# One layer of a hybrid convolution, attention and expert-retrieval model: a value tile in column halves, channel means of one chunk, expert weights behind their gelu, a closing norm by halves

### What does this kernel compute?

```python
p = h_lat @ w_in                       # 1024 -> 2*512 (conv) + 3*512 (q, k, v)
h = a * sigmoid(gate); h = depthwise_conv(h, width=31) + conv_b
mu = mean(h, channels); var = mean(square(h - mu), channels)
conv = silu((h - mu) * rsqrt(var + eps) * g + b)
att = softmax(q @ k.T * scale + bias) @ v      # 8 heads of 64, 576 window keys + 256 context keys
x = x + gt1 * rms_norm(concat(conv, att) @ w_out, g_post_mix)
# PEER: 8 heads x 16 of 16384 experts for each token
s = (h2 @ w_q) . sub_keys; idx, g = product_key_top16(s)
act = gelu(einsum("nd,nhkd->nhk", h2, u_emb[idx]))
f = einsum("nhk,nhkd->nd", g * act, v_emb[idx])
out = x + gt2 * rms_norm(f, g_post_ffn)
```

### What does the change do?

The last value tile (64 tokens, 512 columns) is computed as two halves of 256 columns, whose matmuls alternate and write PSUM partitions 0 to 63 and 64 to 127; the later transposes and products for its rows use the partitions of the head's half. VectorE sums the four channel chunks before each of the two channel means, and TensorE averages the one summed chunk. The weights of a batch of picks follow directly behind the product that completes the batch, and the last two picks are batches of one. The closing norm squares, multiplies and adds by column halves. The two hunks that only declare semaphores are left out.

```diff
...
@@ -450,8 +452,22 @@
         MODB = 8
 
         BATCH = 2
-        BATCHES = NPICK // BATCH
+        BATCHES = NPICK // BATCH + 1
+
+        def picks(b):
+
+            if b >= BATCHES - 2:
+                return range(NPICK - BATCHES + b, NPICK - BATCHES + b + 1)
+            return range(b * BATCH, (b + 1) * BATCH)
+
+        last_picks = {picks(b)[-1]: b for b in range(BATCHES)}
         PER_HEAD = TOPK // BATCH
+
+        V_HALF = D_NA // 2
+
+        def last_rows(u):
+
+            return slice(0, KEY_ROWS[-1]) if u < HEADS // 2 else slice(HD, HD + KEY_ROWS[-1])
 
         block = ctx.enter_context(nc.Block())
 
@@ -577,12 +593,10 @@
                     last = nc.tensor.matmul(out[0:w.shape[-1]], w, m, start=(i == 0), stop=(i == len(terms) - 1))
                 last.then_inc(piece_mm, 1)
 
-            def mean_of(source, c0, signal):
-
-                for c in range(CC):
-                    last = nc.tensor.matmul(bank(LN_BANK)[:, c0:c0 + OWN], mean_w[:], source[:, c, :], start=(c == 0),
-                                            stop=(c == CC - 1))
-                last.then_inc(signal, 1)
+            def mean_of(c0, signal):
+
+                nc.tensor.matmul(bank(LN_BANK)[:, c0:c0 + OWN], mean_w[:], conv_sq[:, 0, :], start=True,
+                                 stop=True).then_inc(signal, 1)
 
             def project(first, count, i, width):
 
@@ -607,6 +621,16 @@
                 project(number[("k", c, 0)], 2, i, KEY_HALF)
             def project_v(t):
                 cols = slice(t * P, t * P + KEY_ROWS[t])
+                if t == TT - 1:
+                    n = number[("v", t, 0)]
+                    wait_read(pe, last_in_bank(n))
+                    for i, (a, b, k) in enumerate([(a, b, k) for a, b in PARTS for k in range(KD)]):
+                        for side in range(2):
+                            last = nc.tensor.matmul(bank(bank_of[n])[HD * side:HD * side + HD, 0:V_HALF], hp[:, k, b, cols],
+                                                    wv_part[:, k, a, V_HALF * side:V_HALF * (side + 1)], start=(i == 0),
+                                                    stop=(i == len(PARTS) * KD - 1))
+                    last.then_inc(piece_mm, 1)
+                    return
                 make(number[("v", t, 0)], [(hp[:, k, b, cols], wv_part[:, k, a]) for a, b in PARTS for k in range(KD)])
 
             wait_split(pe, tiles.index(("v", KD // 2 - 1)))
@@ -616,11 +640,11 @@
                 wait_split(pe, i)
                 project(number[("q", t, OWN0)], 1, i, OWN)
                 if t == 1:
-                    pe.wait_ge(conv_done, CC)
-                    mean_of(conv, 0, mean_mm)
+                    pe.wait_ge(conv_summed, 1)
+                    mean_of(0, mean_mm)
                 if t == 3:
-                    pe.wait_ge(sq_done, 1)
-                    mean_of(conv_sq, OWN, var_mm)
+                    pe.wait_ge(conv_summed, 2)
+                    mean_of(OWN, var_mm)
 
 
             def wait_row_read(m):
@@ -669,9 +693,12 @@
                     pe.wait_ge(pT_act, u)
                     pe.wait_ge(pT_dve, u)
                 for b in range(TT):
-                    r = KEY_ROWS[b]
+                    first, r = b * P, KEY_ROWS[b]
+                    if b == TT - 1:
+                        r = last_rows(u).stop
+                        first = KEYS - r
                     last = nc.tensor.transpose(banks(PT_BANKS)[0:r, b * P:(b + 1) * P],
-                                               score[u % SCORES][:, b * P:b * P + r], ident[:])
+                                               score[u % SCORES][:, first:first + r], ident[:])
                 last.then_inc(prob_turned, 1)
 
             def outputs(g):
@@ -685,11 +712,12 @@
                     pe.wait_ge(att_done, g)
                 cols = slice((g % 2) * P, (g % 2 + 1) * P)
                 for b in range(TT):
-                    r = KEY_ROWS[b]
                     for j in range(2):
                         u = 2 * g + j
-                        last = nc.tensor.matmul(bank(O_BANK)[HD * j:HD * j + HD, cols], v_sb[0:r, b, u * HD:(u + 1) * HD],
-                                                probT[0:r, j, b * P:(b + 1) * P], start=(b == 0), stop=(b == TT - 1))
+                        rows = last_rows(u) if b == TT - 1 else slice(0, P)
+                        d0 = (u % (HEADS // 2) if b == TT - 1 else u) * HD
+                        last = nc.tensor.matmul(bank(O_BANK)[HD * j:HD * j + HD, cols], v_sb[rows, b, d0:d0 + HD],
+                                                probT[rows, j, b * P:(b + 1) * P], start=(b == 0), stop=(b == TT - 1))
                 last.then_inc(out_mm, 2)
 
 
@@ -775,8 +803,7 @@
                                      start=True, stop=True).then_inc(s_mm, 1)
 
             def add_rows(b):
-                for i in range(BATCH):
-                    n = b * BATCH + i
+                for n in picks(b):
                     pe.wait_ge(diag_done, n + 1)
                     pe.wait_ge(uv_in[n % PAIR_BUFS], 16 * (n // PAIR_BUFS + 1))
                     if n == 0:
@@ -786,6 +813,8 @@
                         last = nc.tensor.matmul(bank(F_BANKS + h), diag[n % DIAGS],
                                                 uv_buf[n % PAIR_BUFS][:, D + h * HALF:D + (h + 1) * HALF], start=(n == 0),
                                                 stop=(n == NPICK - 1))
+                        if n == NPICK - 1 and h == 0:
+                            last.then_inc(f_half, 1)
                     last.then_inc(f_mm, 1)
 
 
@@ -870,9 +899,10 @@
                     nc.scalar.copy(k_sb[:, c, c0:c0 + width], src).then_inc(act_read, 1)
                 elif kind == "q":
                     nc.scalar.activation(q[:, c, :], src, ACT.Copy, scale=HD ** -0.5).then_inc(act_read, 1)
+                elif c == TT - 1:
+                    nc.scalar.copy(v_sb[:, c, 0:V_HALF], src[:, 0:V_HALF]).then_inc(act_read, 1)
                 else:
-                    r = KEY_ROWS[c]
-                    nc.scalar.copy(v_sb[0:r, c, :], src[0:r]).then_inc(act_read, 1)
+                    nc.scalar.copy(v_sb[:, c, :], src).then_inc(act_read, 1)
 
             def square_conv():
                 act.wait_ge(centred, 1)
@@ -980,15 +1010,15 @@
 
             def diagonals(b):
                 act.wait_ge(weight_done, b + 1)
-                for n in range(b * BATCH, (b + 1) * BATCH):
+                for n in picks(b):
                     if n >= DIAGS:
                         act.wait_ge(f_mm, n - DIAGS + 1)
                     nc.scalar.activation(diag[n % DIAGS], ident[:], ACT.Copy,
                                          scale=weight[:, n:n + 1]).then_inc(diag_done, 1)
 
             def gelus(b):
-                cols = slice(b * BATCH, (b + 1) * BATCH)
-                act.wait_ge(dot_done, (b + 1) * BATCH)
+                cols = slice(picks(b)[0], picks(b)[-1] + 1)
+                act.wait_ge(dot_done, picks(b)[-1] + 1)
                 nc.scalar.activation(gelu[:, cols], dots[:, cols], ACT.Gelu_apprx_tanh).then_inc(gelu_done, 1)
 
             copy_queries(0)
@@ -1014,10 +1044,14 @@
                 gelus(b)
             diagonals(BATCHES - 1)
             nc.scalar.activation(spare[:, 2:3], eps[:], ACT.Sqrt)
+            act.wait_ge(f_half, 1)
+            nc.scalar.activation(prod[:, 0:HALF], bank(F_BANKS), ACT.Square, accum_out=ssq[:, TT + 2:TT + 3]).then_inc(f_ssq, 1)
             act.wait_ge(f_mm, NPICK)
-            nc.scalar.activation(prod, banks(F_BANKS), ACT.Square, accum_out=ssq[:, TT + 2:TT + 3]).then_inc(f_ssq, 1)
+            nc.scalar.activation(prod[:, HALF:], bank(F_BANKS + 1), ACT.Square, accum_out=y_rest[:, 0:1]).then_inc(f_ssq, 1)
+            act.wait_ge(f_ssq, 2)
             act.wait_ge(f_ms, 1)
-            nc.scalar.activation(std[:, TT + 2:TT + 3], std[:, TT + 2:TT + 3], ACT.Sqrt).then_inc(f_std, 1)
+            nc.scalar.activation(std[:, TT + 2:TT + 3], y_rest[:, 0:1], ACT.Sqrt, bias=y_rest[:, 1:2],
+                                 scale=1.0 / D).then_inc(f_std, 1)
 
 
         @block.gpsimd
@@ -1142,6 +1176,13 @@
                         made[i] = c.up(ins)
                 if tap in LO_AT_TAP:
                     split_weights(LO_AT_TAP[tap])
+            def channel_sum(source):
+
+                c.then_wait(v, nc.vector.tensor_tensor(conv_sq[:, 0:2, :], source[:, 0:2, :], source[:, 2:4, :], ALU.add))
+                nc.vector.tensor_tensor(conv_sq[:, 0, :], conv_sq[:, 0, :], conv_sq[:, 1, :], ALU.add).then_inc(conv_summed, 1)
+
+            v.wait_ge(conv_done, CC)
+            channel_sum(conv)
             for m in range(MODS_BEFORE_CENTRED):
                 add_mod(m)
             split_weights(len(tiles) - 1)
@@ -1149,6 +1190,9 @@
             nc.vector.tensor_tensor(conv, conv, bank(LN_BANK)[:, 0:OWN].unsqueeze(1).to_broadcast([P, CC, OWN]),
                                     ALU.subtract).then_inc(centred, 1)
```

(44 more changed lines are left out.)

### What does the profiler show before the change?

How to read it: one execution, slowest core, us unless ns; L and a number is a source line. 1 busy time by engine, 2 the same in 40 slices (tenths; PEclk the granted TensorE clock), 3 DMA queues, 4 the chain that set the end, 5 groups by cost and what they waited for, 6 DMA issues and landing times.

```text
span 633.7 us, 5895 instructions; the slowest of 8 cores (628.2 to 633.7 us)
## 1 busy us (share of the span) xinstructions
PE 466.1 (74%) x1838; PEld 231.1 (36%) x1844; DVE 371.8 (59%) x989; ACT 169.5 (27%) x399; POOL 124.9 (20%) x139
## 2 busy tenths in 40 slices
PE   2468899998998656686767778768767667676774
PEld 0027655553554632242333334324322222222221
DVE  0059899986887865655545655555555554343443
ACT  1168542234524211311311311221131131111112
POOL 2000000000000332223322322233232323233200
PEclk9997999999999879898999988789888898889788
DMA  8993988496969899999999999999999999999991
GB/s 234 341 312 103 311 287 231 158 293 235 337 221 315 319 302 337 345 338 337 328 336 344 339 342 340 322 344 335 342 337 343 335 341 338 330 344 336 340 337 39
DMA packets 30433, 192.46 MB, mean 304 GB/s; under 512 B 3329, under 2 KB 3585, under 8 KB 9793
## 3 DMA queue, kind: packets, MB, share of 16 engines
q0 software_dynamic: 18432, 134.23, 62.5%
q1 hardware_dynamic: 11970, 57.86, 27.8%
HBM read 191.55 MB, written 0.52 MB: 303 GB/s over the span
## 4 chain that ended last, share of the span: by engine, by line
DMA 58%; DVE 17%; PE 13%; issue 6%; ACT 2%; SPq 2%; POOL 1%; DVEq 0%
DMA wide_reg<-in_peer_uv,idx 23%; DMA ada_reg<-in_peer_uv,idx 19%; DMA macc<-in_peer_uv,idx 9%; PE ps L786 8%; DMA wide_reg<-in_w_in_t 5%; DVE conv_reg L1138 5%; DVE macc L1124 4%; PE ps L577 2%; DMA ada_reg<-in_w_ada 2%; DVE wide_reg L1065 2%; DVE wide_reg L1087 1%; PE ps L673 1%; ACT conv_reg L986 1%; SPq L469 1%; SPq L477 1%
## 5 line engine op out<-in xcount | busy, mean ns | idle before, releaser
L1435 DVE CUSTOM_DVE_ANT_0 wide_reg<-wide_reg,ps 128x1024 f32<-128x1024 f32 x63 | 76.9, 1221 | 94.9 <-DMA wide_reg<-in_peer_uv,idx 94.9
L1041 POOL DMA_INDIRECT ada_reg<-in_peer_uv,idx x52 | 48.9, 941 | 320.7 <-DVE idx L1375 210.8
L1435 DVE CUSTOM_DVE_ANT_0 wide_reg<-ada_reg,ps 128x1024 f32<-128x1024 f32 x52 | 63.5, 1221 | 76.8 <-DMA ada_reg<-in_peer_uv,idx 76.8
L786 PE MATMUL ps<-wide_reg 128*128 128x512 f32 x132 | 67.2, 653 | 19.0 <-ACT wide_reg L986 19.0
L786 PE MATMUL ps<-ada_reg,conv_reg 128*128 128x512 f32 x112 | 58.7, 673 | 29.8 <-ACT conv_reg L986 29.8
L1041 POOL DMA_INDIRECT wide_reg<-in_peer_uv,idx x63 | 59.4, 944 | 104.8 <-PE ps L786 103.3
L786 PE MATMUL ps<-wide_reg,conv_reg 128*128 128x512 f32 x120 | 60.7, 649 | 18.7 <-ACT conv_reg L986 18.7
L786 PE MATMUL ps<-ada_reg,wide_reg 128*128 128x512 f32 x96 | 50.9, 678 | 21.4 <-ACT wide_reg L986 21.4
L577 PE MATMUL ps<-wide_reg 128*128 128x158 bf16 (+2 forms) x480 | 57.1, 282 | 6.1 <-DVE wide_reg L1087 4.2
L992 ACT ACTIVATE conv_reg<-conv_reg 128x2 f32<-128x2 f32 x64 | 13.0, 203 | 144.4 <-DVE conv_reg L1435 144.4
L786 PEld LDWEIGHTS ps<-wide_reg 128*128 128x128 f32 x132 | 27.0, 211 | 60.1 <-issue 31.2
(11 more groups left out here) (186 smaller groups left out, 547.5 us busy)
## 6 DMA issues: line engine op xcount, KB each, us to landing
ada_reg<-in_w_ada SPq DMA_DIRECT2D x20, 1024.0 KB, 8.8
wide_reg<-in_w_in_t SPq DMA_DIRECT2D x20, 512.0 KB, 6.7
wide_reg<-in_w_out SPq DMA_DIRECT2D x4, 1024.0 KB, 13.6
qkv_reg<-in_wq_t SPq DMA_DIRECT2D x4, 1024.0 KB, 25.4
slab_reg<-in_xs SPq DMA_DIRECT2D x6, 512.0 KB, 22.6
qkv_reg<-in_w_ada SPq DMA_DIRECT2D x3, 1024.0 KB, 21.9
slab_reg<-in_wq_t SPq DMA_DIRECT2D x3, 1024.0 KB, 17.1
slab_reg<-in_bias SPq DMA_DIRECT2D x5, 288.0 KB, 7.4
```

The lines of the kernel that those rows point to most:

```text
L786: last = nc.tensor.matmul(bank(F_BANKS + h), diag[n % DIAGS], uv_buf[n % PAIR_BUFS][:, D + h * HALF:D + (h + 1) * HALF], start=(n == 0), s ...
L1041: pool.indirect_dma_start(uv_buf[n % PAIR_BUFS], None, io["peer_uv"], bass.IndirectOffsetOnAxis(ap=idx[:, n:n + 1], axis=0)).then_inc(uv_i ...
L1435: nc.vector.tensor_tensor_reduce(prod, uv_buf[n % PAIR_BUFS][:, 0:D], banks(Y_BANKS), 1.0, 0.0, ALU.mult, ALU.add, dots[:, n:n + 1]).then_ ...
```

### What were the times without the change?

| | before |
|---|---|
| median of 3 runs | 635.67 us |
| lowest, highest | 635.27, 639.32 us |
| the profiled execution, time | 635.52 us |
| its span on the slowest core | 633.7 us |
| spans of the eight cores | 628.2 to 633.7 us |
| TensorE busy | 466.1 us, 74% of the span |
| VectorE busy | 371.8 us, 59% |
| ScalarE busy | 169.5 us, 27% |
| GpSimd busy | 124.9 us, 20% |
| HBM read | 191.55 MB, of it 134.23 MB by the gathers' queue |
| DMA share of the chain of waits | 58% |

### What did the forecast say?

Between front and end the gathers bound the kernel (DMA share 0.99 at 338 GB/s). Front 1.7 us and end 3.9 us sum to 5.6 us, plus perhaps half a microsecond from a fuller queue: 629.6 us, range 625.5 to 633.8.

### Faster or slower?

New time over old: 0.9943, so faster.

| | before | after |
|---|---|---|
| median of the runs | 636.05 us (8 runs) | 632.96 us (8 runs) |
| ratio to before, 95% interval | | 0.9943 (0.9919 to 0.9967) |
| profiled execution, time; span of its slowest core | 635.52; 633.7 us | 632.06; 630.3 us |
| TensorE / VectorE / ScalarE busy | 466.1 / 371.8 / 169.5 us | 470.7 / 379.8 / 169.1 us |

The account below looks back on a forecast made before the run.

Parts of the forecast that it names:

- the front: Up to attention: last value tile in halves, less VectorE's channel sums and their delay of modulation loads; 1.7 us net saved.
- the end: From the last products to the store: earlier weights, single last picks and closing norm by halves; 3.9 us saved.
- a fuller queue: Gathers of the middle batches: buffers return earlier, queue deeper, same rate; 0 us, perhaps half a microsecond.
- The closing norm by halves: Behind the last adds: half of the 1.02 us square hidden, about 0.45 us, and about 1.1 us behind the root.
- The weights without the delay of a product, and the last two picks one by one: At the last product: the queue is cleared, the last matmuls end near 624.2, not 626.6; 2.4 us saved.
- The value tile in column halves gives 2.7 us: In the front: the last value tile's 5.31 us take about half, and the transposes behind start that much earlier.
- The two channel sums cost 1.0 to 1.3 us of VectorE: In the front: both sums with waits delay the additions that free the modulation loads' buffers, 1.0 to 1.3 us.
- The strongest rival: In the front: sums delay modulation loads by their full length and more, gathers start late, 642 us; slower by over 1%: 0.04.
- the one that the wait for each gelu would hold the search for the experts back: Ahead of the gathers: VectorE's new wait for each gelu holds routing back, part of the 642 us case; no separate chance.
- The TensorE time saved by the summed means lies beside this: In the front: TensorE's time saved by averaging one summed chunk was given no size in the 1.7 us net.

Follow-up runs that it names:

- the front alone: Value tile in column halves and channel means of one summed chunk, the end as before, against the kernel before the change: ratio 1.0011 (0.9991 to 1.0030).

### Why was the prediction right in its bounds and too high in its gain?

The forecast was 629.6 us, 6 us less, from 1.7 us in the front, 3.9 us at the end and half a microsecond from a fuller queue. The kernel took 632.96 us, 3.6 us less by the ratio (0.9943, 0.9919 to 0.9967).

The main cause of the measured gain is the end: with the weights right behind each gelu, the last two picks in batches of their own and the closing norm by halves, and all else as before, the kernel took 0.9948 of its time (0.9928 to 0.9968), 3.3 us less. That is nine tenths of the 3.6 us if the middles of the two intervals are taken, and each interval reaches 1.3 to 1.5 us to either side. With the front alone it took 1.0011 (0.9991 to 1.0030).

- **The closing norm by halves: right.** It was put at 1.55 us. From the last add to the first store it takes 2.33 us where it took 3.85, 1.52 us less, on every core.
- **The weights without the delay of a product, and the last two picks one by one: right in mechanism, too high in size where the clock was low.** It was put at 2.4 us, from TensorE's adds at 1.77 us per pick. At full clock it gives 2.1 to 2.3 us: from the last product to the last add, five cores of the changed kernel take 4.1 to 4.4 us, where before took 6.5 us on five of eight (5.9 to 6.9 on all). Three took 4.97, 6.04 and 6.06 us, the two longest on the two cores that ended last. These two had a granted clock of 0.91 and 0.82 from 618 to 624 us, core 4, with 4.34 us, one of 1.00. TensorE had pauses ahead of these adds in both kernels (2.22 us on the slowest core before, 1.86 us on the slowest after), and what decides behind which of them the clock falls, no run isolated. The new weights are not needed for it: over the four profiled kernels with the old weights the clock was at its lower level during the last adds on 6 of 32 cores (where they took 7.95 to 9.51 us), but on none of the eight in the execution before, and on 9 of 32 over the four with the new ones. So it is largely chance that of the two executions compared only the one after had it. The mean gain of the pair is 1.65 us, and over four kernels with each kind of weights 2.0 us (6.79 and 4.76 us); with this part alone the kernel took 0.9975 of its time (0.9954 to 0.9995), 1.6 us less.
- **No gain from a fuller queue in the middle, with half a microsecond allowed: right as the main term.** The gathers move 338 GB/s in both kernels; their median time from issue to landing grew from 22.0 to 23.7 us on the slowest cores. From the first to the last product it is 1.2 us less in 394.5 between the two profiled executions, and 0.7 us less in one further pair on one chip (393.48 with the new weights, 394.19 with the old). On another chip it is 399.05 and 400.05 us with the new ones, 399.78 and 400.23 with the old. So a gain of up to a microsecond may be there, and it is not shown.
- **The value tile in column halves gives 2.7 us: right where the clock held.** At full clock the tile takes 2.81 us for 5.37. On four of eight cores the transposes behind it start 2.76 us sooner after the first biased scores (7.39 us for 10.15). With this part alone the kernel took 0.9968 of its time (0.9952 to 0.9983). The Trainium skill, in TensorEngine Tiling (Array Packing), Theoretical Speedup, allows up to 2x for a dimension of at most 64; the trace agrees, with 1.91.
- **The two channel sums cost 1.0 to 1.3 us of VectorE: right, and partly hidden.** Each takes 0.67 us, 1.33 us together. From the start of the work behind the convolution to the first biased scores it is 27.16 us on the mean for 26.63. In four other kernels without the sums it is 26.91 to 27.13 us, and in two others with them 27.08 and 27.44, so at most about half a microsecond of the sums arrived. The strongest rival, that they would hold the loads back by their full length and more, did not come true, nor did the one that the wait for each gelu would hold the search for the experts back: the first gather starts at 213.72 us on the mean for 214.08.
- **"The TensorE time saved by the summed means lies beside this": here the front failed.** It was taken as worth nothing; it had a price. TensorE's queue in that stretch was 1.8 us shorter (from a mean's first matmul to the next tile it was 1.16 us, and became 0.28 us, twice), so that TensorE waited 2.15 us on the mean ahead of the second pair's scores instead of 0.43 us. On four of eight cores its granted clock then went to the lower of its two levels, 1.2 for 2.4 GHz, through the scores or a part of them and of the value tile, and these cores lost 1.5 to 1.6 us of their 2.76 us (8.86 to 9.02 us for 7.39). Among them were the three whose first gather came last. With the front alone six of eight cores lost it (8.8 to 9.0 us); with the mean products issued four times over, only to keep TensorE as long at work, no core ran at the lower clock there, the pause was 1.11 us at most, and the ratio 0.9982 (0.9963 to 1.0001) instead of 1.0011, two intervals that still meet. The Trainium skill says, in TensorE: Matmul & The Clock Gate, Part 1, that activity releases the throttle on this clock and that it goes back when TensorE idles; the traces agree, 1.00 on all eight cores before the change and 0.83 to 0.86 on four after it, in the window from 142 to 152 us, though behind two pauses of the same length, 2.39 and 2.60 us, it did not go back.
- **A cost that the prediction did not have:** 0.61 us between the first transposes and the residual sum, the same on all cores, in all five profiled kernels with the value tile in halves. VectorE's second copy for each of the last four heads goes to the upper 64 partitions, and the pair of copies holds VectorE for 0.76 us instead of 0.54 us. That these copies are the cause is read from the timelines; no run isolated them. The first query products took 0.64 us more on the mean as well, which moves with the clock from one execution to the next (4.35 and 4.99 us in two kernels with the old front). Over the three kernels with the old value tile the mean is 4.60 us and over the five with the halves 4.96, so a part of it may be the change's; no run settles that.

So of the front's 1.7 us, 0.36 us reached the first gather on the mean of the cores and none on the latest core (216.00 us for 215.74), and of the end's 3.9 us about 3.2 us were there on the mean. These two make up most of the 2.4 us that were missing. The forecast took one core for all; the time is that of the slowest, and there the last adds began at the lower clock, so that only 0.43 us of the weights' 2.4 us came at its end (6.47 us on the slowest core before, 6.04 on the slowest after).

What stays open: with everything but the sums the kernel took 0.9937 of its time (0.9914 to 0.9960), which is not told apart from the whole change, though in a kernel without the new end the summed means cost 0.43%. The cores that end last set the time, and in both kernels the two that ended last had the lower clock in the last adds.

### What carries over to other kernels?

Work taken off an engine that is not the bottleneck can cost time when that engine is TensorE: count the pause that it leaves in the next wait, for the matmuls behind the pause may run at the lower clock, and these can be on the path. Shorten the work at the very end first: what stands between the last arrival and the store (a delayed weight, a whole-row pass) is paid on every core, and cutting it gave most of this change's gain: 1.52 us from the closing norm on every core, and 2.1 to 2.3 us from the weights where the clock was full. In a stage bound by the transfer rate, earlier free buffers only move the wait from the issue into the queue.

### What did the runs show of the hardware that was not expected?

- The granted clock fell after pauses of TensorE that are only 2.3 us long or a little more, with TensorE close to fully busy before them. It is not certain: in the changed kernel pauses of 2.34, 2.36, 2.54 and 2.67 us were followed by the lower clock, and pauses of 2.39 and 2.60 us were not. At this place in the eight profiled kernels, 64 cores in all, it fell behind eleven pauses of 2.32 to 4.00 us, and behind none of the others, which were 1.98 us or less but for those two. At the end of the kernel, where TensorE idles about a third of the time, the lower clock also came behind a pause of 1.86 us.
- Two matmuls side by side on 64 columns each, of 256 moving columns in bf16, ran at 1.91 times the speed of one after the other (2.81 us for 5.37), and the clock stayed full under them.
- A VectorE copy from PSUM into the upper 64 partitions follows a copy over all 128 less tightly than one into the lower 64: from the start of the copy of 256 columns to the start of the next one it is 0.44 us for 0.34 us, on every core of five kernels.
- With all eight cores in the same dense stretch, from 112 to 146 us, TensorE busy for 31.4 us or more of the 34, the granted clock was 0.98 to 1.00 on every core, before and after the change.
